# First feed-forward layer of a decoder layer: four SBUF homes for the pairs' activations, another VectorE order in its output phase, folding and mixer loads later

### Which function is being tuned?

```python
def _swiglu(h, w_in, w_out):
    gate, up = jnp.split(h @ w_in, 2, axis=-1)
    return (jax.nn.silu(gate) * up) @ w_out
...
def reference(x, mem, w_ffn1_in, w_ffn1_out, ln1_g, ln1_b, w_mix_in, hgrn_lb, hgrn_gnorm,
              pool_w, pool_scale, w_mix_out, ln2_g, ln2_b, xa_wq, xa_wk, xa_wv, xa_wo,
              ln3_g, ln3_b, w_ffn2_in, w_ffn2_out, ln4_g, ln4_b):
    lower_bounds = jnp.cumsum(jax.nn.softmax(hgrn_lb.astype(jnp.float32), axis=0), axis=0)
    h = x                              # (8, 2048, 1024) float32; D_FF = 2816, 256 memory tokens
    for l in range(DEPTH):             # DEPTH = 1, ALPHA = 2 ** 0.25
        h = _layernorm(ALPHA * h + 0.5 * _swiglu(h, w_ffn1_in[l], w_ffn1_out[l]), ln1_g[l], ln1_b[l])
        h = _layernorm(ALPHA * h + _parallel_mixer(h, w_mix_in[l], lower_bounds[l], hgrn_gnorm[l],
                                                  pool_w[l], pool_scale[l], w_mix_out[l]),
                       ln2_g[l], ln2_b[l])
        h = _layernorm(ALPHA * h + _memory_attention(h, mem, xa_wq[l], xa_wk[l], xa_wv[l], xa_wo[l]),
                       ln3_g[l], ln3_b[l])
        h = _layernorm(ALPHA * h + 0.5 * _swiglu(h, w_ffn2_in[l], w_ffn2_out[l]), ln4_g[l], ln4_b[l])
    return h
```

### What was edited?

The diff does five things. It gives the eight pairs four homes in turn, so that pairs 5, 4, 6 and 7 are loaded after pairs 0, 1, 2 and 3 have ended, and the loads of pairs 2 and 3 stand earlier in the SyncE queue. It puts VectorE's instructions of the output phase in another order: the next pair's sums behind this pair's evictions (13.3, 15.7 and 17.4 us of the plan behind the pair's first product, where they stood at 5.7, 8.1 and 10.4), and the layer norms' steps later, with their stores, casts, transposes and `zt` loads. It moves the folding of attention weights 24 us of the plan later (and 0.10 us a piece closer), its first loads with it (from 50 to 82 us and from 52 to 86 and 93 us behind F1), and the first two pairs' loads behind it (from 267.5 to 283 us behind F1). It loads the mixer weights after pairs 4 and 5, in another order and layout. It places some clears and loads at the mixer's start later.

```diff
--- before.py
+++ after.py
@@ -149,6 +149,11 @@
         return t_end(g) + LN[what]
     if g == 59:
         return t_end(g) + dict(std=1.9, cen=2.9, nrm=4.8, store=6.1).get(what, 0.2)
+    if g < 16:
+        own = dict(cen=7.0, nrm=9.1, store=10.4, nb=10.5, tr=11.6) if halves(g) == (1, 0) else dict(
+            cen=7.9, nrm=11.2, store=12.5, nb=12.6, tr=13.7)
+        if what in own:
+            return t_end(g) + own[what]
     at = dict(sum=0.2, mean=1.4, sq=1.7, std=2.9, cen=5.6, nrm=6.9, store=8.3, nb=8.4, tr=9.7) if halves(g) == (1, 0) else dict(
         sum=0.8, mean=2.0, sq=2.3, std=3.5, cen=5.4, nrm=7.9, store=9.3, nb=9.4, tr=10.7)
     return t_end(g) + at[what]
@@ -217,7 +222,7 @@
 
 
 def t_prep(p):
-    return F1 + 80.0 + 3.15 * p
+    return F1 + 104.0 + 3.05 * p
 
 
 def weave(*streams):
@@ -391,7 +396,7 @@
         def hpair(base):
             return Alloc(base, base + 2816).bf16(11, 4, 128)
 
-        HP = [hpair(P_S + 5376), hpair(P_S)] + [hpair((P_WI, P_HP)[P % 2]) for P in range(2, 8)]
+        HP = [hpair(base) for base in (P_S + 5376, P_S, P_WI, P_HP, P_S, P_S + 5376, P_WI, P_HP)]
         A = Alloc(P_S + 8192, P_END)
         hs1 = {name: A.bf16(11, 128) for name in ("M5", "M1")}
 
@@ -456,7 +461,7 @@
         Gl = A.f32(4, 4)
         G = A.f32(4, NT)
         A = Alloc(P_S, P_END)
-        wm = {k: A.bf16(KC, 512) for k in "fqig"}
+        wm = {k: A.bf16(KC, 512) for k in "fiqg"}
         wm["v"] = wvp
         MT = [A.bf16(KC, 128), A.bf16(KC, 128)]
         on = [A.bf16(512), A.bf16(512)]
@@ -600,7 +605,8 @@
                     yield need - 40.0
                     e.wait_ge(sem("x_cast"), n + 1)
                 else:
-                    yield max(need - 14.0, t_end(SEQ[n - 4]) + 6.3)
+                    old = SEQ[n - 4]
+                    yield max(need - 14.0, t_end(old) + 6.3 if old >= 16 else ln_at(old, "tr") + 0.4)
                     e.wait_ge(sem(f"z_store{n % 4}"), 16 * (n // 4))
                     nb_done(e, n - 4)
                 z_load(e, n).then_inc(sem(f"z_load{n % 4}"), 16)
@@ -947,7 +953,7 @@
             last = ("prep", len(PREP) - 1)
             for part, (m0, m1) in enumerate(((0, 10), (10, 11))):
                 for P in range(2):
-                    yield F1 + STEP * (4 * (19 + 2 * part)) + 4.5 + P
+                    yield F1 + (283.0, STEP * 84 + 4.5)[part] + P
                     if (part, P) == (0, 0):
                         e.wait_ge(full(last), after(last))
                         for sl in range(2):
@@ -956,15 +962,15 @@
                     e.wait_ge(sem("h_st1"), 16 * 2)
                     e.dma_start(out=HP[P][:, m0:m1, :, :].rearrange("p m q t -> p (m q t)"),
                                 in_=H_OUT[:, P, m0:m1, :].rearrange("p m r -> p (m r)")).then_inc(sem(f"hp{P}"), 16)
-            for P in range(2, 8):
-                if P < 4:
-                    yield OUT1 + 6.5 + P
+            for P, old_pair in ((2, None), (3, None), (5, 0), (4, 1), (6, 2), (7, 3)):
+                if old_pair is None:
+                    yield OUT1 + 1.0 + 0.4 * P
                     for s in (42, 43):
                         e.wait_ge(full(("up", 0, 1, s)), after(("up", 0, 1, s)))
                     for sl in range(2):
                         e.wait_ge(sem(f"h_st{sl}"), 16 * 11)
                 else:
-                    old = ("V3", 0, (P - 2) // 4, (P - 2) % 4)
+                    old = ("V3", 0, old_pair // 4, old_pair % 4)
                     yield t_prod(*old[1:], "V3") + PR + 1.0
                     e.wait_ge(full(old), after(old))
                 e.dma_start(out=HP[P].rearrange("p m q t -> p (m q t)"),
@@ -1011,18 +1017,18 @@
                 else:
                     old = (0, (P - 1) // 4, (P - 1) % 4)
                     for k, (out, x, y, op) in enumerate(new):
-                        yield t_prod(*old, "P1") + (5.7, 8.1, 10.4)[k]
+                        yield t_prod(*old, "P1") + (13.3, 15.7, 17.4)[k]
                         e.wait_ge(sem(f"hp{P}"), 16 * (2 if P < 2 else 1))
                         if k < 2:
                             key = (("V1", "R1")[k],) + old
                             e.wait_ge(full(key), after(key))
                         e.tensor_tensor(out, x, y, op).then_inc(sem("h1_sum"), 1)
                 key = ("P1", 0, half, p)
-                yield t_prod(0, half, p, "P1") + 3.0
+                yield t_prod(0, half, p, "P1") + 2.6
                 e.wait_ge(full(key), after(key))
                 e.wait_ge(sem("h1_sum"), h1_count(P, "M7"))
                 e.tensor_tensor(a22, a21, a22, ALU.add).then_inc(sem("h1_sum"), 1)
-                yield t_prod(0, half, p, "P1") + 6.4
+                yield t_prod(0, half, p, "P1") + 10.3
                 e.tensor_tensor(a21, a21, a11, ALU.subtract).then_inc(sem("h1_sum"), 1)
 
         def pair1_pe(e):
@@ -1293,13 +1299,13 @@
 
         def prep_load_pool(e):
             for ti in range(2):
-                yield t_prep(0) - 30.0 + ti
+                yield t_prep(0) - 22.0 + ti
                 e.wait_ge(full(("x", 12 + ti)), after(("x", 12 + ti)))
                 e.wait_ge(sem("band_st"), 16)
                 e.dma_start(out=xb[4 + ti], in_=mem_d[ti * 128:(ti + 1) * 128, :]).then_inc(sem(f"mem{ti}"), 16)
             for ld in range(9):
                 if ld < 2:
-                    yield t_prep(0) - 28.0 + ld
+                    yield t_prep(0) - 18.0 + 7.0 * ld
                     e.wait_ge(sem("band_st"), 16)
                 else:
                     last = ("prep", pieces_of(ld - 2)[-1])
@@ -1509,16 +1515,17 @@
             e.wait_ge(full(F1_OUT), after(F1_OUT))
 
         def mix_load_pool(e):
-            for n, k in enumerate("fiqg"):
-                yield OUT1 + 2 * PT + 3.0 + 10.0 * n
-                if n == 0:
-                    e.wait_ge(full(("V3", 0, 0, 1)), after(("V3", 0, 0, 1)))
+            for n, k in enumerate("figq"):
+                last = ("V3", 0, 1, n // 2)
+                yield t_prod(*last[1:], "V3") + PR + 1.0 + 6.0 * (n % 2)
+                e.wait_ge(full(last), after(last))
                 b = "qfig".index(k)
                 e.dma_start(out=wm[k].rearrange("p k n -> p (k n)").rearrange("p (r e) -> p r e", e=2048),
                             in_=wmi_d[b].rearrange("p (r e) -> p r e", e=2048)).then_inc(sem(f"mix_w{k}"), 16)
             yield END1 + 0.5
             ffn1_done(e)
             e.memset(Lc, 0.0).then_inc(sem("m_l0"), 1)
+            yield END1 + 4.6
             e.memset(Sf, 0.0)
             e.memset(Sb[0], 0.0)
             e.memset(sT[0], 0.0)
@@ -1526,12 +1533,12 @@
             e.dma_start(out=bands, in_=band_d).then_inc(sem("bands"), 16)
             e.dma_start(out=wvp.rearrange("p k n -> p (k n)"), in_=wvp_d).then_inc(sem("mix_wv"), 16)
             for nh in range(2):
-                yield END1 + 1.0 + nh
+                yield END1 + 5.0 + nh
                 e.dma_start(out=wmo[:, nh].rearrange("p k n -> p (k n)").rearrange("p (r e) -> p r e", e=2048),
                             in_=wmo_d[nh].rearrange("p (r e) -> p r e", e=2048)).then_inc(sem(f"mix_o{nh}"), 16)
 
         def att_load_pool(e):
-            for kind, to, src, name, part in (("f", K2, k2_d, "k2", 0), ("i", V2, v2_d, "v2", 0), ("q", K2, k2_d, "k2", 1),
+            for kind, to, src, name, part in (("f", K2, k2_d, "k2", 0), ("i", K2, k2_d, "k2", 1), ("q", V2, v2_d, "v2", 0),
                                               ("g", V2, v2_d, "v2", 1)):
                 yield t_w(3) + max(PROJ_AT[kind]) + KV
                 for k in range(4):
```

### What did one profiled run look like?

How to read it: one execution, slowest core, us unless ns; L and a number is a source line. 1 busy time by engine, 2 the same in 40 slices (tenths; PEclk the granted TensorE clock), 3 DMA queues, 4 the chain that set the end, 5 groups by cost and what they waited for, 6 DMA issues and landing times.

```text
span 1359.0 us, 21217 instructions; the slowest of 8 cores (1347.5 to 1359.0 us)
## 1 busy us (share of the span) xinstructions
PE 1264.4 (93%) x6455; PEld 600.2 (44%) x6455; DVE 720.7 (53%) x1006; ACT 424.1 (31%) x889; POOL 310.8 (23%) x487
## 2 busy tenths in 40 slices
PE   6996999999999599699999899999989999999995
PEld 5542555444444244244444444444434444444442
DVE  2310112223357575558878798866666683222386
ACT  1321222222124245463644454433211233111131
POOL 2420111110023232223223342222220241000042
PEclk9997999999999799899999999999999999999998
DMA  8967889895538983815446779799898235444031
GB/s 154 172 124 139 148 186 177 177 179 129 193 126 192 229 250 109 219 29 123 115 137 173 210 169 201 167 189 190 167 198 140 62 125 140 78 77 79 1 113 74
DMA packets 135644, 199.18 MB, mean 147 GB/s; under 512 B 79728, under 2 KB 95344, under 8 KB 131952
## 3 DMA queue, kind: packets, MB, share of 16 engines
q0 software_dynamic: 23616, 80.82, 33.9%
q1 hardware_dynamic: 111632, 115.96, 30.7%
q10 hardware_dynamic: 288, 1.05, 0.2%
HBM read 198.25 MB, written 50.92 MB: 183 GB/s over the span
## 4 chain that ended last, share of the span: by engine, by line
PE 73%; DVE 8%; DMA 7%; issue 6%; ACT 2%; POOL 2%; DVEq 0%; ACTq 0%; POOLq 0%; SPq 0%
PE ps L534 62%; PE ps L1154 6%; PE ps L1050 4%; DMA arena<-wf_in 3%; DMA arena<-hs 2%; DVE arena L1632 1%; DMA arena<-x 1%; DVE arena L753 1%; PE ps L542 1%; DVE arena L1019 1%; ACT arena L724 1%; DVE arena L748 1%; DVE arena L638 0%; DVE arena L679 0%; DMA arena<-arena 0%
## 5 line engine op out<-in xcount | busy, mean ns | idle before, releaser
L534 PE MATMUL ps<-arena 128*128 128x512 bf16 (+2 forms) x4656 | 966.0, 368 | 42.7 <-DMA arena<-wf_in 20.1
L534 PEld LDWEIGHTS ps<-arena 128*128 128x128 bf16 x4656 | 446.9, 98 | 539.2 <-issue 56.2
L926 DVE SCALAR_TENSOR_TENSOR arena<-arena,ps 128x512 bf16<-128x512 f32 x88 | 60.3, 686 | 265.0 <-PE ps L534 258.1
L903 ACT ACTIVATE arena<-ps 128x512 f32<-128x512 f32 x132 | 78.8, 597 | 292.1 <-PE ps L534 292.0
L1050 PE MATMUL ps<-arena 128*128 128x512 bf16 x616 | 137.1, 383 | 20.1 <-DVE arena L1192 17.2
L1154 PE MATMUL ps<-arena 128*128 128x512 bf16 (+1 forms) x627 | 133.7, 375 | 0.0
L1267 POOL DMA_DIRECT2D arena<-wf_in x73 | 39.9, 547 | 383.9 <-PE ps L534 368.9
L931 DVE SCALAR_TENSOR_TENSOR arena<-arena,ps 128x512 bf16<-128x512 f32 x88 | 60.5, 687 | 121.6 <-PE ps L534 118.1
L748 DVE SCALAR_TENSOR_TENSOR arena<-arena 128x1024 f32<-128x1024 f32 x63 | 80.7, 1281 | 44.3 <-POOL arena L707 43.4
L1050 PEld LDWEIGHTS ps<-arena 128*128 128x128 bf16 x616 | 60.0, 98 | 96.6 <-issue 27.2
L1154 PEld LDWEIGHTS ps<-arena 128*128 128x128 bf16 x627 | 61.0, 98 | 72.6 <-issue 2.1
(11 more groups left out here) (148 smaller groups left out, 877.5 us busy)
## 6 DMA issues: line engine op xcount, KB each, us to landing
arena<-wf_in POOLq DMA_DIRECT2D x73, 512.0 KB, 7.8
resid<-arena SPq DMA_DIRECT2D x48, 512.0 KB, 4.7
arena<-resid SPq DMA_DIRECT2D x48, 512.0 KB, 4.6
hs<-arena SPq DMA_DIRECT2D x22, 512.0 KB, 8.4
arena<-wf_out POOLq DMA_DIRECT2D x44, 256.0 KB, 12.4
arena<-x SPq DMA_DIRECT2D x18, 512.0 KB, 5.5
arena<-hs SPq DMA_DIRECT2D x6, 1408.0 KB, 8.5
out<-arena SPq DMA_DIRECT2D x15, 512.0 KB, 2.7
```

The costliest lines, as they stand in the source:

```text
L534: ins = e.matmul(out, l, r, start=(i == 0), stop=(i == n - 1))
L903: e.activation(sg[n % 2], ps(key), AF.Silu).then_inc(free(key), 1)
L926: e.scalar_tensor_tensor(hst[k % 2][:, :, 2 * (j % 2) + tg, :], sg[n % 2].rearrange("p (a b) -> p a b", a=4), factor, ps(uk).rearrange("p ...
```

### How fast was the old version?

| what | value |
|---|---|
| time before, median of 3 runs | 1368.67 us (1361.4, 1368.67, 1518.67) |
| profiled execution: its own time | 1360.58 us |
| profiled execution: span of its slowest core (core 7) | 1359.0 us (cores 1347.5 to 1359.0) |
| TensorE busy | 1264.4 us, 93% of the span |
| VectorE busy | 720.7 us, 53% |
| ScalarE busy | 424.1 us, 31% |
| GpSimd busy | 310.8 us, 23% |
| DMA moved | 199.18 MB, mean 147 GB/s |

### What did the forecast say?

TensorE was taken as the bound: about 19 us from the input phase plus 19 from the output phase made 38, less 4 for new waits, so 34 us below some 1364: 1330 us, range 1316 to 1346.

### Faster or slower?

New time over old: 0.9883, so faster.

The changed kernel takes 1351.05 us beside 1368.67 us for the kernel before, medians of five runs each. Now and then an execution of any of these kernels runs some per cent longer at a lower clock, so the times are medians of all runs and the ratios compare the undisturbed ones. The ratio is 0.9883, with a 95% interval of 0.9849 to 0.9917: about 16 us faster, or 1.2%, where 34 us were forecast. That is within 2%, which the forecast gave a chance of 0.13. The profiled execution took 1348.51 us; the span of its slowest core, now core 5, is 1347.0 us. The forecast's range ended at 1346 us.

What follows compares the result with a forecast made beforehand.

Steps and rivals of the forecast that it cites:

- The input phase: Input phase: GpSimd's stand at the bands' store and TensorE's waits of 2.59 and 13.55 us would go, about 19 us.
- The output phase: Output phase: TensorE's waits behind late activations and sums would go, with the lower clock after them, about 19 us.
- Four homes as the cure of the wait for pair 4: Output phase: a whole pair of time more per load would end VectorE's 10.93 us wait; part of about 19 us.
- Evictions ahead of sums: Output phase: evictions put ahead of sums would no longer make TensorE wait behind them; part of about 19 us.
- The allowance of 4 us for new small waits: Taken off the gain: 4 us for folding close before the first pair's load, nearly full VectorE and tight `zt` loads.
- The wait at the mixer's start: Mixer's start: the wait of 11.4 us is on the path and stays, hanging on work after the last product.
- The rival named ahead of the run: Folding makes TensorE wait for its weights; `zt` loads stall VectorE, giving back 4 to 5 us per pair: 1370 us.

### Why was the prediction right in its direction and wrong in its size?

The forecast was 34 us less; the measured ratio of 0.9883 makes it about 16 us. **The main cause of the outcome:** the change takes out the two long waits that it was read to take out, one in the input phase and one in pair 3 of the output phase (pairs are counted from 0). But its mixer loads and its burst of folding loads slow other, smaller transfers that TensorE depends on, and TensorE waits for those instead. With seven eighths of three of the four mixer weights left out, the output phase shrank from 156.7 to 147.0 us and the time to 1337.87 us, ratio 0.9794. That is 9.7 of the 12.8 us that were missing in the output phase.

- **The input phase, 19 us forecast, 10 us measured.** The step was that the GpSimd queue would no longer stand at the bands' store, and that both waits for the layer's own weights would go. They went, on all cores (13.4 to 16.8 us a core, with a median of 14.6 us; the forecast took the slowest core's 16.1). What was missed is a new wait: `mem` and two folding weights now go out within 4 us beside the layer's own loads, a store of activations took 25 us there, and TensorE waits 4.2 to 6.0 us for it on every core. The output phase starts at 366.0 us instead of 375.9 (medians of the cores). With one of the two folding weights issued later it starts at 360.8 us. With the folding's old times put back the ratio is 0.9965, so the later folding is worth about 11 us of the 16.
- **The output phase, 19 us forecast, 6.2 us measured.** This is the step that failed. It took the mixer loads' move away from the pairs' loads as free, and priced only the waits that would go. Those went (up to 12.1 us in pair 3, on every core). Pair 4's load had taken 20.6 us in the kernel before, with two mixer loads issued beside it, while the median of such loads was 8.5 us. But the mixer loads, 1024 KB each, now run in pairs 5 and 6, where they slow the layer norms' stores, transposes and the loads of `x`; TensorE's waits in the output phase are 11.9 us (median of the cores), beside 17.2 us before, with one of 5.2 to 9.8 us in pair 6 on every core.
- **Four homes as the cure of the wait for pair 4.** With the old homes put back alone, that wait did not return, so the homes were not what ended it. With the sums' old places put back too it did not return either: pairs' loads landed in a median of 8.1 us on one core before 460 us. That leaves the mixer loads' move, to which the 20.6 us point, or the layer norms' later times, which no run puts back together with the homes. The homes are worth 7.4 us of the output phase in another place: the loads of pairs 6 and 7 keep clear of the mixer's. The middle core's span is 7.7 us longer without them; in the times of the slowest core the intervals overlap.
- **Evictions ahead of sums.** Right. From 368 to 455 us, in the first five pairs, TensorE's waits are 0 to 1.6 us a core (before, the small waits behind sums made 5.1 us on core 7, over the whole phase). With homes and sums both put back the output phase takes 175.8 us, with the homes alone 164.1, and the ratios are 1.0021 and 0.9901, with intervals apart. This was measured beside the late mixer loads; what the order brings with those loads in their old place no run shows.
- **The allowance of 4 us for new small waits.** It was too small. It named late loads of `x` from the later layer norms, and they came: VectorE waits 2.0 to 8.3 us for one on seven cores. With the old layer-norm times none is left, and none with the mixer loads cut, so it takes both. The larger wait, for a transpose, was not named and stays with the old times. Putting those back shortened the phase by 3.7 us; cutting the mixer loads did by 9.7. VectorE was also called nearly full, but from 379 to 545 us it was busy for 107.2 of 166 us.
- **The wait at the mixer's start.** It was to stay, and did: 11.4 us before, 10.8 us after, each on its slowest core.

The rival named ahead of the run was partly near. Folding pressed against the output weights' loads was to make TensorE wait for its own weights; it waits for a store instead, 4.2 to 6.0 us. The loads into `zt` were to stall VectorE in every pair; they did in pair 6, and not enough to take the gain back.

These lines of the kernel before, core 7, stand behind the 20.6 us: pair 4's load by the chain of waits, the two mixer loads beside it, and the pairs' loads from 366 to 530 us with their median time to landing.

```profile
431.61 20.60 DMA arena<-hs
```

```profile
430.54 0.62 POOL L1517 DMA_DIRECT2D arena<-wmi  x1
...
439.15 0.60 POOL L1517 DMA_DIRECT2D arena<-wmi  x1
```

```profile
arena<-hs SPq DMA_DIRECT2D x6, 1408.0 KB, 8.5
```

The Trainium skill, "DMA: Bandwidth & Descriptors", section "Queues, rings and completion order", says that a DMA engine alternates between the queues that have work for it, packet by packet. What the runs show fits with it: with the GpSimd queue's large loads cut away the SyncE queue's stores on one core landed in 3.4 us instead of 7.9. The alternation itself no run here shows.

### What carries over to other kernels?

When a transfer is late, compare its landing time with that of its like elsewhere in the same trace before calling it a matter of buffers: 20.6 us against 8.5 us pointed to contention, and with the mixer loads moved away the load was no longer late even in its old home. And when large loads are moved off one critical transfer, list the small transfers of the stretch they are moved to, and which engine waits for each: here the planned order only moved the contention. Read a gain from the middle core as well as from the slowest: cutting the mixer loads gave 12 us on the one and 7.6 us on the other.

Planned gaps in a queue's order are no gaps in time: two loads planned 7 us apart, with nothing to wait for between them, were issued 0.5 us apart.

### What did the runs show of the hardware?

- DMA transposes issued by the SyncE queue suffer as much as the stores from large loads of the GpSimd queue. On core 0 of the changed kernel the transposes landed in a median of 3.6 us before 450 us and in 8.1 us from 450 to 500 us, the stores in 3.2 and 7.5 us, while the loads of `x` went from 3.9 to 4.6 us only (one on core 5 took 14.27). The queue itself stood longer at a transpose: 4.08 and 6.88 us on core 5, where the eight before 450 us took 1.24 to 2.37 us; so all that stood behind it was late too.
- A wait costs more than its length. After the 8.37 us wait of the changed kernel, TensorE's granted clock was 0.50 from 480 to 490 us, the lower of its two levels, and 11 matmuls took 4.85 us, where 11 took 2.54 us at the end of the output phase. The Trainium skill, "TensorE: Matmul & The Clock Gate", section "What's actually happening", names these levels as 1.2 and 2.4 GHz. The two durations agree roughly, with 1.9 times between them.

TensorE's clock and DMA share on core 5 of the changed kernel (stretch, length, busy time and count of each engine, PEclk, DMA share, GB/s):

```profile
480.00:490.00 10.00, 4.85 (x11) 1.46 (x11) 1.88 (x2) 2.38 (x4) 1.33 (x3) 0.50 1.00 183
```
